# Scaling a chunk's output by its normaliser on ScalarE in place of VectorE

**Trace summary.** How to read it: one execution, slowest core, us unless ns; L and a number is a source line. 1 busy time by engine, 2 the same in 40 slices (tenths; PEclk the granted TensorE clock), 3 DMA queues, 4 the chain that set the end, 5 groups by cost and what they waited for, 6 DMA issues and landing times.

```text
span 956.0 us, 16149 instructions; the slowest of 8 cores (944.5 to 956.0 us)
## 1 busy us (share of the span) xinstructions
PE 846.3 (89%) x5081; PEld 439.4 (46%) x5081; DVE 583.3 (61%) x1007; ACT 313.3 (33%) x687; POOL 225.1 (24%) x267
## 2 busy tenths in 40 slices
PE   0698999876776879999899999999999999899995
PEld 0343545543433434545454544545454465454442
DVE  3553234678778657766565756666575554656764
ACT  2432235532332255632221111212111123446453
POOL 1000027744444112110120020202000000455564
PEclk9898999999999899999999999999999999999998
DMA  8750144316135491122143051513209042011212
GB/s 191 184 154 10 34 89 97 118 45 158 50 119 107 147 180 42 45 67 45 50 90 83 23 111 45 133 45 79 76 23 175 3 89 46 0 67 46 91 67 89
DMA packets 18867, 79.15 MB, mean 83 GB/s; under 512 B 2770, under 2 KB 3538, under 8 KB 14562
## 3 DMA queue, kind: packets, MB, share of 16 engines
q0 software_dynamic: 4464, 29.91, 17.5%
q1 hardware_dynamic: 14322, 48.21, 15.5%
HBM read 94.97 MB, written 13.08 MB: 113 GB/s over the span
## 4 chain that ended last, share of the span: by engine, by line
PE 69%; DVE 13%; issue 6%; DMA 6%; ACT 3%; POOL 1%; DVEq 1%; ACTq 0%; POOLq 0%; SPq 0%
PE psum L334 66%; DVE arena L929 2%; DMA arena<-w_in 2%; DMA arena<-sC 2%; DMA arena<-xT 1%; PE psum L531 1%; DVE arena L1023 1%; ACT arena L824 1%; DVE arena L1137 1%; DMA arena<-gscr 1%; DVE arena L1024 1%; DVE arena L1025 1%; DVE arena L1074 1%; POOL arena L1445 1%; DVE arena L1042 1%
## 5 line engine op out<-in xcount | busy, mean ns | idle before, releaser
L334 PE MATMUL psum<-arena 128*128 128x512 bf16 (+4 forms) x4428 | 813.0, 343 | 50.6 <-DVE arena L929 19.1
L334 PEld LDWEIGHTS psum<-arena 128*128 128x128 bf16 (+1 forms) x4428 | 397.4, 100 | 432.3 <-issue 80.1
L1125 DVE TENSOR_TENSOR arena<-arena,psum 128x512 f32<-128x512 f32 x240 | 160.2, 684 | 36.0 <-PE psum L334 35.5
L849 ACT ACTIVATE arena<-psum 128x512 f32<-128x512 f32 (+2 forms) x160 | 81.9, 515 | 297.1 <-PE psum L334 278.6
L1162 DVE TENSOR_TENSOR arena<-arena,psum 128x512 bf16<-128x512 f32 (+2 forms) x160 | 92.3, 583 | 132.4 <-ACT arena L849 130.3
L1375 POOL DMA_DIRECT2D arena<-w_down x8 | 4.4, 546 | 283.9 <-DVE arena L1117 152.9
L824 ACT ACTIVATE arena<-arena 128x1024 bf16<-128x1024 f32 x45 | 47.3, 1051 | 53.2 <-POOL arena L1445 39.9
L1445 POOL TENSOR_TENSOR arena<-arena 128x512 f32<-128x512 f32 (+1 forms) x38 | 47.9, 1280 | 12.3 <-DVE arena L1234 11.7
L1137 DVE SCALAR_TENSOR_TENSOR arena<-arena 128x1024 bf16<-128x1024 f32 x30 | 43.3, 1442 | 8.7 <-POOL arena L1394 5.9
L929 DVE SCALAR_TENSOR_TENSOR arena<-arena 128x512 bf16<-128x512 f32 (+3 forms) x64 | 31.9, 568 | 24.1 <-ACT arena L659 24.1
L835 ACT ACTIVATE arena<-psum 128x1024 bf16<-128x1024 bf16 x30 | 30.4, 1016 | 38.5 <-PE psum L531 38.5
(11 more groups left out here) (190 smaller groups left out, 579.3 us busy)
## 6 DMA issues: line engine op xcount, KB each, us to landing
arena<-w_up POOLq DMA_DIRECT2D x8, 1024.0 KB, 10.1
arena<-w_down POOLq DMA_DIRECT2D x8, 1024.0 KB, 9.1
arena<-sC SPq DMA_DIRECT2D x16, 512.0 KB, 4.2
yT<-arena SPq DMA_DIRECT2D x15, 512.0 KB, 2.6
arena<-xT SPq DMA_DIRECT2D x6, 1024.0 KB, 7.1
arena<-xR SPq DMA_DIRECT2D x3, 2048.0 KB, 9.7
arena<-gscr SPq DMA_DIRECT2D x16, 256.0 KB, 3.8
sCo<-arena SPq DMA_DIRECT2D x8, 512.0 KB, 2.7
```

The costliest lines, as they stand in the source:

```text
L334: inst = pe.matmul(out, l, r, start=(i == 0), stop=(i == len(pairs) - 1))
L849: act.activation(out=rtmp[i % 2][:, 0:n], in_=Pf(banks.of('up', fb, fc, tb))[:, 0:n], func=AF.Relu).then_inc(*ACT.up('relu', i))
L1125: dve.tensor_tensor(out=xr(t)[:, hs], in0=xr(t)[:, hs], in1=Pf(banks.of(*key, t, half)), op=ALU.add).then_inc(*DVE.up('out', *key, t, half))
```

**Timings so far.**

- time, median of 3 runs: 956.11 us
- profiled execution: its own time, its span: 957.66 us, 956.0 us
- TensorE busy: 846.3 us (89%)
- VectorE busy: 583.3 us (61%)
- ScalarE busy: 313.3 us (33%)
- GpSimd busy: 225.1 us (24%)
- the product L1057, first and last start: 156.1 us, 332.8 us

**Reference program.**

```python
def step(carry, xs):                      # one chunk
    C, n, m = carry
    ...
    scores = jnp.einsum('bthd,bshd->btsh', qc, kc) * dmat
    decay = jnp.exp(m_inter - m_t)
    num = (jnp.einsum('btsh,bshv->bthv', scores, vc)
           + decay[..., None] * jnp.einsum('bthk,bhkv->bthv', qc, C))
    den = jnp.sum(scores, axis=2) + decay * jnp.einsum('bthk,bhk->bth', qc, n)
    h = num / jnp.maximum(jnp.abs(den), jnp.exp(-m_t))[..., None]
    ...
    C_new = cdec[..., None, None] * C + jnp.einsum('bsh,bshk,bshv->bhkv', w, kc, vc)
...
hm = hm * lax.rsqrt(jnp.mean(hm * hm, axis=-1, keepdims=True) + EPS)
hm = hm * mh_norm.astype(f32).reshape(MLSTM_HEADS, HEAD_DIM)
hm = hm.reshape(B, S, MLSTM_W) * jax.nn.sigmoid(og.astype(f32))
```

**Modification.** The product `nsb * fsc` leaves VectorE, where it is one call over four heads with `fsc` broadcast along the head. On ScalarE it becomes four calls, one per head, each a copy with a per-partition scale. It stands behind the copy of the state and ahead of the second dense slot; the last chunk's stands behind the loop. The waits follow the engine: `back` waits for ScalarE, and the copy of the numerators also for `u1` and `hn` of two steps earlier.

```diff
@@ back @@
-                pe.wait_ge(*DVE.at('hn', i))
+                pe.wait_ge(*ACT.at('hn', i))
@@ ScalarE @@
+            def scaled(i):
+                act.wait_ge(*POOL.at('pw', i))
+                if i >= 2:
+                    act.wait_ge(*PE.at('hT', i - 2))
+                for h in range(4):
+                    act.activation(out=hn[i % 2][:, h, :], in_=nsb[i % 2][:, h, 0:128], func=AF.Copy, scale=fsc[i % 2][:, h:h + 1]).then_inc(*ACT.up('hn', i))
...
                     act.activation(out=Cb[(i + 1) % 2][:, :, 0:129], in_=Cst[:, :, 0:129], func=AF.Copy).then_inc(*ACT.up('Cb', i + 1))
+                if i > 0:
+                    scaled(i - 1)
                 dense(i, 1)
                 act.wait_ge(*PE.at('num', i))
                 if i >= 2:
-                    act.wait_ge(*DVE.at('hn', i - 2))
+                    act.wait_ge(*DVE.at('u1', i - 2))
+                    act.wait_ge(*ACT.at('hn', i - 2))
...
                 if i + 2 < NT:
                     expo(i + 2)
+            scaled(NT - 1)
@@ VectorE @@
-            def scaled(i):
-                dve.wait_ge(*POOL.at('pw', i))
-                if i >= 2:
-                    dve.wait_ge(*PE.at('hT', i - 2))
-                dve.tensor_tensor(out=hn[i % 2], in0=nsb[i % 2][:, :, 0:128], in1=fsc[i % 2].unsqueeze(2).broadcast_to([128, 4, 128]),
-                                  op=ALU.mult).then_inc(*DVE.up('hn', i))
...
                 DVE.table['dve', ('Cst', i)] = DVE.n
-                if i > 0:
-                    scaled(i - 1)
                 dense(DENSE[3 * i + 1])
...
                 dve.scalar_tensor_tensor(out=u1[i % 2], in0=ssn[i % 2], scalar=1.0 / 128, in1=den2, op0=ALU.mult, op1=ALU.add).then_inc(*DVE.up('u1', i))
-                if i == NT - 1:
-                    scaled(i)
```

**Forecast.** The prediction took VectorE's in-order queue to pace the chunk loop; 1.55 us saved per six chunks, about 4 us at most over sixteen, was counted as 3 us, giving 953.0 us, with 949.5 to 957.0 us holding it 8 times in 10.

**Effect.** Run time stayed within half a per cent, down by 0.23%.

The kernel after takes 954.64 us, the median of 11 runs, against 957.07 us for the kernel before in the same comparison: a ratio of 0.9977, with a 95% interval of 0.9967 to 0.9988, so about 2.2 us faster. Ratios here leave out runs that were disturbed, so they can differ a little from the ratio of two medians.

The account below looks back on a forecast made before the run.

Parts of the forecast that it names:

- the second of its chances: For the whole kernel, a time within 0.3% of the kernel before, given a chance of 0.36.
- What bounds the loop: Chunk loop: VectorE's in-order queue sets the pace; TensorE idles 24.5 us in ten waits for the state sum before the numerators.
- How much of the product is on the path: Chunk loop: of some 14 us of VectorE time, 1.55 us per six chunks counts, about 4 us at most, 3 counted.
- The rule of one in three: Chunk loop: of three chunks only the one with a full convolution behind the state sum gains; elsewhere VectorE waits for TensorE.
- its two places on the chain: Over 75 us, about six chunks, the chain runs through the product on VectorE twice, for 0.87 and 0.68 us.
- ScalarE's calls: Behind the state copy: four calls per chunk, about 1.2 us, delay the numerator copy, squares and next exponential, not reaching TensorE.
- The prediction's slower case: Chunk loop: delayed numerator copy and squares bind, 1.2 us in six or so chunks, nothing gained, near 961 us; slower 0.14.

**Why the prediction was right.**

The main cause of the measured outcome: the product's leaving VectorE's queue is worth about 6 us, and about two thirds of it goes to TensorE's clock. With idle matmuls, their results thrown away, ahead of the numerators, which keep the clock at 2.4 GHz in nearly all of the loop, the kernel before took 950.92 us (ratio 0.9933) and the changed one 944.47 us (0.9868). Without them the change is worth a ratio of 0.9977, 2.2 us, because the convolution steps of the slowest core ran at a granted clock of 0.90 after and 0.94 before. The convolution steps are the eleven chunk steps from the fifth on; the three ahead of them are the output-gate steps, and the last stretch is what follows the last state sum, VectorE's addition into the state, up to the last chunk's transposes.

The prediction gave 953.0 us, 949.5 to 957.0 us, and faster as the likeliest outcome at 0.50, with 0.36 for a time within 0.3%. The time measured was 954.64 us. The side and the range held, and the ratio of 0.9977 lies within 0.3%, on the second of its chances. That 3 us forecast and 2.2 us measured lie so close is luck: a gain of about 6 us was put at 3 us, and the clock, which took about 4 us of it, was left out.

- *What bounds the loop.* The prediction said that VectorE's in-order queue paces it, because TensorE waits for the state sum before it can reuse the PSUM pair of the numerators. That holds. In the convolution steps, before and after, the numerators start 1.1 to 1.2 us after the start of the state sum. With the clock held up, taking the product out of this queue shortened the eleven steps from 130.22 to 124.00 us.

- *How much of the product is on the path.* The prediction counted 1.55 us per six chunks and 3 us in all, because only one step in three, the one with a full convolution right behind the state sum, was to gain and VectorE was to wait for TensorE in the others. This term was mis-sized: it measured 6.22 us in the convolution steps and 1.15 us behind them. The rule of one in three didn't fit the rows it came from: of its two places on the chain, the one at 298.87 us lies in such a step, the one at 247.51 us in a step of another kind. Between the two kernels with idle matmuls, the four steps with a full convolution right behind the state sum gained 2.3 us (12.66 to 12.04 us in one, nothing in another), and the three of the other kind 3.5 us, up to 1.4 us each (13.30 to 11.89 us), more than the product's own 0.87 us; the other four gained 0.4 us. Why the three gain more than the product isn't shown: a small copy behind it went from 1.01 to 0.43 us in two of them, but to 1.62 us in the third, which gained 1.1 us as well.

- *ScalarE's calls.* The prediction said 1.2 us per chunk, not reaching TensorE. Four calls took 1.26 us, one of them 387 ns and not 297 ns, but overlapping. The Trainium skill, page "ScalarE: Activation LUTs", section "What ACT_TABLE_LOAD costs", gives about 93 ns for each operand that is a pointer and about as much for the overlap of back-to-back calls; the trace agrees, with 387 against 297 ns and 1.26 us for four. In the convolution steps the delay reached nothing: with the four calls left out from the third chunk to the last but one they took 135.73 us, with them 135.94 us. In the output-gate steps it did. There VectorE has little to do and waits for the squares, so the delayed numerator copy came straight through, and these steps grew from 28.98 to 30.12 us. In the third of them, the only one in which the calls were left out, that cost can be told apart: 11.22 us without them, 12.21 us with them. The timelines of one gate step show it. Before, the state sum, the numerator copy and the small sum behind the squares:

```profile
164.46 0.67 DVE L1074 TENSOR_TENSOR arena<-arena,psum 128x516 f32<-128x516 f32 x1
...
166.78 0.60 ACT L781 ACTIVATE arena<-psum 128x516 f32<-128x516 f32 x1
...
168.86 0.82 DVE L1083 SCALAR_TENSOR_TENSOR arena<-arena 128x4 f32<-128x4 f32 x1 [2.78 <-ACT arena L784]
...
172.60 0.68 DVE L1074 TENSOR_TENSOR arena<-arena,psum 128x516 f32<-128x516 f32 x1
```

  After, the same step with the four calls in it:

```profile
161.43 0.67 DVE L1078 TENSOR_TENSOR arena<-arena,psum 128x516 f32<-128x516 f32 x1
...
162.79 1.26 ACT L772 ACTIVATE arena<-arena 128x128 bf16<-128x128 f32 x4
...
164.91 0.59 ACT L791 ACTIVATE arena<-psum 128x516 f32<-128x516 f32 x1
...
166.97 0.16 DVE L1085 SCALAR_TENSOR_TENSOR arena<-arena 128x4 f32<-128x4 f32 x1 [4.54 <-ACT arena L794]
...
170.29 0.68 DVE L1078 TENSOR_TENSOR arena<-arena,psum 128x516 f32<-128x516 f32 x1
```

  From the first state sum to the numerator copy it is 3.48 us after the change, 2.32 us before; to the small sum 5.54 us, 4.40 us before; to the next state sum 8.86 us, 8.14 us before. The prediction's slower case, six or so chunks hit like this with nothing gained, was this mechanism, but it binds in these three steps alone. Its sum was off too: six times 1.2 us is 7.2 us, which makes 963 us and not 961 us.

- *TensorE's clock.* The prediction didn't have it. On the page before, the clock row stands at 9 in nearly all of the loop, and a 9 there covers anything from 0.90 up, so it can't tell 0.90 from 1.00; the granted clock of the stretch can. A fall costs time: the same step of the changed kernel took 12.04 us on a core whose clock stayed up and 13.72 us on one where it fell, behind the same wait of 2.72 us. By the granted clock, the convolution steps had (1 - 0.94) x 136.71 x 2 = 16 us at 1.2 GHz before and (1 - 0.90) x 135.94 x 2 = 27 us after. That cost them 6.5 us before and 11.9 us after, against the kernels with idle matmuls. In the trace's clock records of the slowest core five falls lie in these steps before and eight after; over all eight cores it is four to seven before, and six or eight after. Each of them began 0.4 to 2.3 us after the start of a state sum, around the end of TensorE's wait for it. The Trainium skill, page "TensorE: Matmul & The Clock Gate", section "HAM oscillation — how this bites in real kernels", describes a loop whose waits, there for DMA, make the clock fall, so that the next work starts slow at each turn; the trace agrees on the slow start, with 5.30 us in place of 3.62 us for sixteen matmuls behind a wait, but not on each turn: on the other core the same wait was followed by no fall.

So the sum of the slowest core comes out: + 1.14 us in the gate steps, - 0.77 us in the convolution steps, - 2.16 us in the last stretch, - 1.79 us in all, beside 2.2 us by the ratio. The last stretch gains by a fall of the clock that no longer lies in it and, as far as can be told from what is left over, by the product of the chunk before; not by the last product: with that one alone on ScalarE, and the other fifteen on VectorE, the kernel took 956.58 us, a ratio of 0.9998 (0.9989 to 1.0007).

What stays open is why the clock fell more often after the change. The waits ahead of the numerators didn't grow: 30.7 us in all before, 29.8 us after. The three steps of the slowest core in which the clock fell only after the change had waits of 2.72, 2.73 and 2.46 us before and 2.37, 2.72 and 2.45 us after. A wait of 2.72 us was followed by a fall on one core and not on the other, so the length of the wait alone doesn't decide it. That the falls take the gain is shown; what sets their number is not.

**What to carry to other kernels.**

Where TensorE waits a few microseconds in every step of a loop, look at the granted clock of that stretch by itself before pricing a relief of the engine that it waits for: here about 6 us of relief arrived as 2.2 us, and filling the waits with matmuls whose results are thrown away was worth more than the change itself (957.18 to 950.92 us alone, to 944.47 us together with the change). Price moved work in each kind of step: the same four ScalarE calls cost nothing that could be told in the convolution steps and made three gate steps 1.1 us longer, where VectorE waited for what stood behind them.

**What the runs showed of the hardware.**

More work made TensorE's loop shorter. With eighty idle matmuls more, 72 of them in the eleven convolution steps, these went from 135.94 to 124.00 us with the change, and from 136.71 to 130.22 us without it, with the granted clock at 1.00 and 0.99 in place of 0.90 and 0.94.

Cores of one execution, running the same program, were in different clock patterns: the convolution steps of the changed kernel took 132.2 to 132.4 us on four cores and 135.7 to 135.9 us on the other four, and with idle matmuls 124.0 us on all eight.

A ScalarE copy of 128x128 whose scale is a column of factors took 387 ns, 90 ns more than the square of the same tile with a constant scale (297 ns), an operation that differs in its function as well; issued four in a row they took 1.26 us.
